# Two-layer token-mixer and MoE kernel: three small products on another engine, inverse roots on GpSimd, and two sets of projection jobs at other places

### Which function is being tuned?

```python
h = modulate(rmsnorm(x, g_pre_mix), shift, scale)          # pre-mix norm
p = h @ w_in                                               # columns of four mixers
ys = retention(p), hgrn2(p), attention(p), gated_deltanet(p)
m = sum(sigmoid(h @ w_merge[n]) * (ys[n] @ w_branch[n]) for n in range(4))
x = x + gate * rmsnorm(m @ w_out, g_post_mix)              # post-mix norm
f = ec_moe(modulate(rmsnorm(x, g_pre_ffn), ...))           # pre-ffn norm, 16 experts
x = x + gate2 * rmsnorm(f, g_post_ffn)                     # post-ffn norm
# rmsnorm(x) = x * rsqrt(mean(x*x) + eps) * g
# gated_deltanet solves a unit lower triangular system per chunk of 64 tokens
```

### What does the change do?

Four edits:

1. Of the gd merge products that fall into the substitution, DVE makes three itself, at the heads of steps 0, 11 and 22 (layer 0: jobs 3, 4, 5) or 0, 9 and 20 (layer 1: jobs 1, 2, 3). POOL keeps the others and all DMA issues.
2. The inverse roots of the pre-mix, post-mix, pre-ffn and post-ffn norms go to POOL, per tile: an add of eps and a power of -0.5, both on 128x1. Square is scaled so that its sum is the mean. The first mid norm's two halves are added by a third POOL instruction. Square of the first half of an output tile no longer waits for the second half's matmuls.
3. The jobs of hg's slot 2 go into retention: one in each of the first four steps (first two in layer 1), one in the closing scan, and one behind the matmuls L1108, while ACT and DVE make the retention's norm.
4. In hg, merge gate, sigmoid, branch and product of job n go into step n+1; the last gate and branch go into the closing scan, the last sigmoid ahead of the copies of the scan's result, the last product behind the scan.

```diff
+        def rsqrt_pool(out, mean):
+            pchain(nc.gpsimd.tensor_tensor(out, mean, eps_col.to_broadcast([P, out.shape[1]]), ALU.add))
+            return nc.gpsimd.tensor_tensor(out, out, tab("half").to_broadcast([P, out.shape[1]]), ALU.pow)
+        def norm_rstd_pool(pool, L):
+            for i in range(NT):
+                pool.wait_ge(sem("squared"), squared(L) + i + 1)
+                rsqrt_pool(stat[:, 16 + i:17 + i], stat[:, i:i + 1]).then_inc(sem("rstd"), 1)
...
+        def hg_gate_jobs(L, place):
+            end = len(proj_jobs(L, *GROUP_SLOTS["hg"][2]))
+            if place == "scan":
+                return [end - 2]
+            if place == "norm":
+                return [end - 1]
+            return [place - 1] if 1 <= place <= end - 2 else []
...
                 if n < len(steps):
                     sums_of(n)
-                    gate(n)
+                    if n >= 1:
+                        gate(n - 1)
...
-                if n < len(steps):
-                    branch(n)
+                if 1 <= n < len(steps):
+                    branch(n - 1)
...
+            gate(len(steps) - 1)
+            branch(len(steps) - 1)
...
+        def gd_dve_products(L):
+            first = gd_jobs_at(L, "substitution")[0]
+            if first > 1:
+                return {0: first - 1, 11: first, 22: first + 1}
+            return {0: first, 9: first + 1, 20: first + 2}
+        def gd_product_dve(dve, L, k):
+            r = gd_keys(L)[k][0]
+            dve.wait_ge(sem("merge_gate"), merge_before(L) + r + 1)
+            dve.wait_ge(sem("branch_out"), 2 * mid_before(L) + k + 1)
+            nc.vector.tensor_tensor(g_mp, g_mp, g_me, ALU.mult).then_inc(sem("merge_prod"), 1)
...
             for q, i in enumerate(out_tiles(L)):
+                st = stat[:, 8 * (q % 2):8 * (q % 2) + 8]
+                pool.wait_ge(sem("squared"), mid_squared(L, q, 0))
+                pchain(nc.gpsimd.tensor_tensor(st[:, 2:3], st[:, 0:1], st[:, 1:2], ALU.add))
+                rsqrt_pool(st[:, 4:5], st[:, 2:3]).then_inc(sem("rstd"), 1)
+                pool.wait_ge(sem("squared"), mid_squared(L, q, 1))
+                rsqrt_pool(st[:, 7:8], st[:, 5:6]).then_inc(sem("rstd"), 1)
                 pool.wait_ge(sem("xg_done"), mid_before(L) + q + 1)
                 pool.dma_start(xn_ffn[L][tok_tile(q), :], XN(i)).then_inc(sem("mid_stored"), 16)
...
+            for hf, q, i in halves(L):
+                pool.wait_ge(sem("squared"), post_squared(L, q))
+                rsqrt_pool(stat[:, 16 + q:17 + q], stat[:, q:q + 1]).then_inc(sem("rstd"), 1)
+                if q >= 2:
+                    store(q - 2, i - 2)
```

More of the change, by code:

```diff
@@ L130, in constants @@
     put("eps", np.full((P, 1), EPS))
+    put("half", np.full((P, 1), -0.5))
     f32 = np.ascontiguousarray(np.concatenate(cols, 1))
@@ L800, in norm_stats_act @@
                     act.wait_ge(sem("x_loaded"), 16 * NT)
[L801 to L804, removed]
+                nc.scalar.activation(XN(i), XF(i), ACT.Square, scale=D ** -0.5, accum_out=stat[:, i:i + 1]).then_inc(sem("squared"), 1)
         def norm_act(act, L):
@@ L818, in norm_evac_act, with squared, mid_squared, post_squared @@
             ins.then_inc(sem("n1_evac_act"), 1)
+        def squared(L):
+            return sum(NT + 3 * len(out_tiles(L2)) for L2 in range(L))
+        def mid_squared(L, q, second):
+            return squared(L) + NT + 2 * q + 1 + second
+        def post_squared(L, q):
+            return squared(L) + NT + 2 * len(out_tiles(L)) + q + 1
+        def rsqrt_pool(out, mean):
[5 more added lines that the diff above has]
+                rsqrt_pool(stat[:, 16 + i:17 + i], stat[:, i:i + 1]).then_inc(sem("rstd"), 1)
         def norm_scale_dve(dve, L):
-            dve.wait_ge(sem("rstd"), 3 * L + 1)
             for i in range(NT):
+                dve.wait_ge(sem("rstd"), squared(L) + i + 1)
                 nc.vector.tensor_scalar(XN(i), XF(i), stat[:, 16 + i:17 + i], None, ALU.mult).then_inc(sem("xn_done"), 1)
@@ L848, in norm_pe, with proj_pe @@
                 ins.then_inc(sem("n1_turned"), 1)
-        def proj_pe(pe, L, g):
+        def proj_pe(pe, L, g, slots):
             pe.wait_ge(sem("n1_evac_act"), before(L, "n1_evac_act") + NT)
             pe.wait_ge(sem("n1_evac_dve"), before(L, "n1_evac_dve") + NT)
[L856 to L881, removed]
@@ L892, in proj_act @@
                 act.wait_ge(sem("yT"), ended("yT", L, "at") + 1)
[L893 to L923, removed]
+            for s in slots:
+                for at in range(len(proj_jobs(L, *GROUP_SLOTS[g][s]))):
+                    proj_job_act(act, L, g, s, at)
                 if g == "gd" and s == 0:
@@ L1000, in ret_act @@
                     own(i - 1)
+                for at in hg_gate_jobs(L, i):
+                    proj_job_act(act, L, "hg", 2, at)
             own(NT - 1)
@@ L1099, in end_pe @@
         def end_pe(pe, L, g):
+            if g == "ret":
+                for at in hg_gate_jobs(L, "scan"):
+                    proj_job_pe(pe, L, "hg", 2, at)
             pe.wait_ge(sem("bd"), 2 * ended("scanned", L, g) + 2)
@@ L1110, in end_pe @@
                 ins.then_inc(sem("inter"), 1)
+            if g == "ret":
+                for at in hg_gate_jobs(L, "norm"):
+                    proj_job_pe(pe, L, "hg", 2, at)
             turn_y_pe(pe, L, g, lambda i, b: O_of[g][:, i, P * b:P * b + P])
@@ L1162, in end_act @@
             nc.scalar.activation(ex, G, ACT.Sigmoid).then_inc(sem("sq"), 1)
+            if g == "ret":
+                for at in hg_gate_jobs(L, "scan"):
+                    proj_job_act(act, L, "hg", 2, at)
+            if g == "hg":
+                hg_gate_act(act, L, len(hg_steps(L)) - 1)
             bd_act(act, L, g)
@@ L2810, in post_pool, with store @@
                 pool.dma_start(XN(i), ffn[L][tok_tile(q), :]).then_inc(sem(f"ffn_loaded{hf}"), 16)
-            for hf, q, i in halves(L):
+            def store(q, i):
                 pool.wait_ge(sem("post_done"), mid_before(L) + q + 1)
@@ L2917, in _ @@
                 at_pe(pe, L)
[L2918 removed]
+                proj_pe(pe, L, "gd", range(3))
                 gd_pe(pe, L)
```

174 lines of the change are left out of this document (123 added, 51 removed).

### Where does the old version spend its time?

One profiled execution on the slowest core, in us unless ns is written; L12 is line 12 of the kernel. 1 busy time (PEld: TensorE's weight loads), 2 busy tenths in 40 slices (PEclk: granted clock), 3 DMA queues, 4 the chain that ended last, 5 costly groups with the idle time before them and its releaser, 6 DMA issues.

```text
span 3747.1 us, 41132 instructions
## 1 busy us (share of the span) xinstructions
PE 3174.0 (85%) x17118; PEld 1609.1 (43%) x17118; DVE 831.0 (22%) x1852; ACT 814.1 (22%) x1373; POOL 643.1 (17%) x872
## 2 busy tenths in 40 slices
PE   6998997999797995999999598979997897777774
PEld 3454554564366442333333245445644643222221
DVE  1002223213514015110111203242244403200001
ACT  2113333334112134000000303333241214000001
POOL 0200112001621200112211120130034120111111
PEclk9998988999887987999999799879998898899997
DMA  5231104342320304899999211111024033799996
GB/s 212 90 113 48 37 24 151 130 159 71 74 54 5 124 34 168 316 388 384 390 387 350 73 56 40 57 46 62 34 68 96 7 124 155 278 399 406 400 405 264
DMA packets 241740, 625.59 MB, mean 167 GB/s; under 512 B 48588, under 2 KB 57632, under 8 KB 241472
## 3 DMA queue, kind: packets, MB, share of 16 engines
q1 hardware_dynamic: 217536, 556.87, 39.2%
q0 software_dynamic: 24064, 66.73, 6.3%
HBM read 576.89 MB, written 46.66 MB: 166 GB/s over the span
## 4 chain that ended last, share of the span: by engine, by line
PE 70%; DMA 11%; DVE 5%; issue 5%; ACT 4%; POOL 3%; SPq 3%; DVEq 0%; ACTq 0%; POOLq 0%
PE psum L2599 16%; PE psum L871 12%; DMA ring<-w_exp_down 7%; PE psum L2483 4%; PE psum L2451 4%; PE psum L1429 4%; PE psum L1660 4%; PE psum L1793 3%; SPq L648 2%; POOL regA L1819 1%; PE psum L1675 1%; PE psum L867 1%; PE psum L717 1%; PE psum L1437 1%; PE psum L1693 1%
## 5 line engine op out<-in xcount | busy, mean ns | idle before, releaser
L2599 PE MATMUL psum<-ring,regA 128*32 128x256 f32 (+1 forms) x3072 | 454.4, 502 | 58.3 <-DMA ring<-w_exp_up 35.8
L2599 PE MATMUL psum<-hy,regA 128*32 128x256 f32 (+1 forms) x3072 | 443.3, 494 | 57.1 <-DMA hy<-w_exp_gate 32.1
L871 PE MATMUL psum<-ring,hy 128*128 128x512 f32 (+3 forms) x1312 | 466.9, 516 | 3.4 <-ACT hy L816 3.4
L871 PEld LDWEIGHTS psum<-ring,hy 128*128 128x128 f32 x1312 | 247.3, 192 | 216.9 <-issue 199.1
L2599 PEld LDWEIGHTS psum<-hy,regA 128*32 128x32 f32 (+1 forms) x3072 | 152.3, 124 | 345.7 <-issue 255.6
L2599 PEld LDWEIGHTS psum<-ring,regA 128*32 128x32 f32 (+1 forms) x3072 | 151.7, 126 | 342.5 <-issue 232.5
L1793 PE MATMUL psum<-ring,hy 128*128 128x512 f32 x320 | 146.3, 611 | 35.3 <-ACT regA L1807 35.3
L2695 DVE TENSOR_TENSOR regA<-regA,psum 128x512 f32<-128x512 f32 (+1 forms) x48 | 27.3, 597 | 596.8 <-PE psum L2599 596.8
L1429 PE MATMUL psum<-ring,hy 128*128 128x512 f32 x320 | 143.8, 603 | 3.6 <-DMA ring<-w_merge 3.6
L1660 PE MATMUL psum<-ring,hy 128*128 128x512 f32 x320 | 143.7, 602 | 0.0
L2483 PE MATMUL psum<-ring,hy 128*128 128x512 f32 x320 | 142.6, 606 | 0.0
(11 more groups left out here) (444 smaller groups left out, 4157.4 us busy)
## 6 DMA issues: line engine op xcount, KB each, us to landing
hy<-w_exp_gate SPq DMA_DIRECT2D x60, 2048.0 KB, 13.3
ring<-w_exp_down SPq DMA_DIRECT2D x60, 2048.0 KB, 12.3
ring<-w_exp_up SPq DMA_DIRECT2D x32, 2048.0 KB, 12.3
hy<-w_exp_up SPq DMA_DIRECT2D x32, 2048.0 KB, 16.3
ring<-w_ada SPq DMA_DIRECT2D x24, 2048.0 KB, 7.9
ring<-w_merge SPq DMA_DIRECT2D x16, 2048.0 KB, 8.5
ring<-w_in SPq DMA_DIRECT2D x12, 2048.0 KB, 12.2
ring<-w_out SPq DMA_DIRECT2D x4, 2048.0 KB, 11.2
```

Of the source, the lines that this page charges most:

```text
L871: ins = nc.tensor.matmul(psum[:, n % 2, a:b], hT[:, k, tok_tile(j)], wt[:, k, a:b], start=(k == 0), stop=(k == KB - 1))
L2599: ins = nc.tensor.matmul(psum[cn * g:cn * g + cn, bank + j, 0:width], x[:, 4 * hf + k, c0:c0 + cn], w[:, k, width * g:width * g + width], ...
```

### How long did it take before?

| | |
|---|---|
| time, median of 3 runs | 3750.37 us (3747.81 to 3754.61) |
| profiled execution: time / span | 3748.86 us / 3747.1 us |
| granted TensorE clock, mean | 0.914 |
| PE / DVE / ACT / POOL busy | 3174.0 / 831.0 / 814.1 / 643.1 us |

### What was predicted before the run?

PE, busy 3174.0 of 3747.1 us, was taken as the bound, so only its waits could be won. Terms of -26, -24.0, -9.6 and -14.3 summed to -73.9, from 3750.4 to 3676 us, range 3662 to 3695.

### What happened to the run time?

The edit saved 1.7% of the run time.

The changed kernel takes 3687.53 us in the median (3681.38 to 3691.03, 4 runs) against 3750.51 for the kernel before: ratio 0.9829, 95% interval 0.9812 to 0.9847, or 63 us less. The profiled execution has 3690.3 us and a span of 3688.2. The forecast was 3676, with 3662 to 3695 as its range; the sum of the terms was 11 us too large.

The account below looks back on a forecast made before the run.

Parts of the forecast that it names:

- The products: Gated DeltaNet substitution: DVE's three products free PE from 17 us waits; -14 us in layer 0, -12 in layer 1.
- the second wait: Substitution, layer 0: POOL's product 6 can be starved to about 1016, so gate 8 starts near 1018 instead of 1016.6.
- the inverse was not last in layer 0: Substitution, layer 0: DVE ends 1 to 2 us later, at no cost, as the inverse was not last.
- The roots: Norms: roots on POOL, a power taken as 0.19 us, save two table loads of 1.28 us per root; -24.0 us.
- the pre-mix scaling can begin with the early tiles while the last is not there: Between the layers: early tiles scaled ahead of the last, 0.7 us each, taking the stretch from -6.6 to -7.7 us.
- Slot 2: Retention: hg's slot 2 jobs partly fill PE's waits; -5.2 us in layer 0, -4.4 in layer 1, -9.6 in all.
- hg's later jobs: hg: merge jobs one step later fill PE's waits; -9.0 us in layer 0, -5.3 in layer 1, -14.3 in all.
- (a): Rival, norms: roots dearer, a power of 1.3 us (+8.5) or POOL starved by DVE (+6.4); 3683 or 3691 us; chance 0.19.
- the prediction's own sign for that: Between the layers: the forecast is wrong if POOL's roots stand waiting beside DVE's two-input pairs.
- (b): Rival, substitution: the products win half, 8 to 12 us lost through POOL's DMA work or starved product 6; 3686 us; chance 0.16.
- (c): Rival, gates: larger gain, PE standing less before slow gates, 1.8 us at each of five places; 3667 us; chance 0.08.
- (d): Rival, norms: slower than before if a POOL power takes 4.1 us or more, 3806 us at 6; chance 0.04.

Follow-up runs that it names:

- e5: The changed kernel run again with no edit: 3686.39 us, ratio 0.9821 to the kernel before.
- e6: The changed kernel with DVE's merge products taken out, so POOL makes all products: 3708.24 us, ratio 0.9882 to the kernel before.
- e9: The changed kernel with all products on POOL and DVE only waiting for three of them at the step heads: 3689.65 us, ratio 0.9830 to the kernel before.
- e1: The kernel before with only the change that DVE makes three of the substitution's products: 3727.01 us, ratio 0.9933.
- e7: The changed kernel with the power on POOL made twice per root: 3696.54 us, ratio 0.9860 to the kernel before.
- e10: The changed kernel with the six pre-mix roots ahead of the last two stores, DVE's order unchanged: 3677.15 us, ratio 0.9799 to the kernel before.
- e8: The changed kernel with pre-mix roots ahead of the last two stores and DVE's evacuations between the scalings: 3676.85 us, ratio 0.9806 to the kernel before.
- e3: The kernel before with only hg's slot 2 jobs moved into retention: 3744.41 us, ratio 0.9970.
- e2: The kernel before with only the inverse roots moved to POOL: 3737.89 us, ratio 0.9953.
- e4: The kernel before with only hg's merge jobs made one step later: 3733.90 us, ratio 0.9946.

### Why was the prediction right, and where it was not?

The measured 63 us lie within the range but 11 below the sum of 73.9. The mechanisms of the four parts were there; that the whole came so near is in part misses that offset each other, as said below.

- **The products.** Right in the mechanism. Sigmoid and gate followed as laid out, up to 2.74 us (3 forecast) ahead of gate 7. That layer 0 gave 13.9 for 14 is partly luck: the second wait, 1.5 us ahead of gate 8, did not come, and gate 7 ran 3.1 us slow, which the sum did not have. Layer 1's -12 in all is -13.7 by e5 and e6. e9 shows the mechanism, POOL shut out by DVE's chain. The Trainium skill, "SBUF — State Buffer", section "Who interferes with whom", has the blocking, with the shared port pair held for the whole of one instruction. The earlier trace rows and e9 show the blocking, but not its end after one instruction: it lasted 24.46 and 10.73 us, through many. In layer 0 the step "the inverse was not last in layer 0" held, but 5.5 us were lost behind it at a lower clock, which the sum did not have either; e1, e7 and e10 lost 1.2 to 2.6 there.
- **The roots.** A power was priced at 0.19 us; it is 0.56. The mid norms came out all the same, at -6.0 and -6.4 for -5.4 (-7.5 in the first trace's layer 1), and the last norm at -3.3 (-2.2 in e5) for -3.6. Between the layers a step failed. The first part of that sum held: 4.35 us became 1.70 (2.3 forecast), and from the start of the first square to DVE's first pre-mix scaling it takes 19.2 us for 25.6, 6.4 less for 6.6 forecast. What failed is the step behind it, "the pre-mix scaling can begin with the early tiles while the last is not there". The roots of the early tiles were not earlier: all six stand behind the last store in POOL's queue, so scaling went at 1.2 us a tile and ended 2.7 us later than at the old pace, and DVE's evacuations, with PE's wait of 3.96 us, stand behind all of it. Forecast -7.7; the stretch from the last expert matmul to PE's first job fell by 2.2 us (3.4 in e5). e8 got 4.0 of the missing back.
- **Slot 2.** Layer 0 was forecast at -5.2 and gave -0.4 to -2.7 in the traces of after, e3 and e5, and -6.2 in e8. The scan's job and its transposes are hidden (PE's wait of 6.45 is 1.64), but one of the jobs in the steps ran slowly in the first trace (5.55 us for 3.72), the scan's job took 4.99, and in kernels without edit 3 the same stretch moved by 0.0 to +2.9 us (e1, e2, e4), so that a term of 5 us is hardly to be read there. The sum had taken every job at the full clock. Layer 1 gave -4.1 in e3 for -4.4.
- **hg's later jobs.** -11.6 and -7.0 for -9.0 and -5.3: of the right kind, sized low by 4 us. The slow restart, priced at 3 us on gate 0, costs 1.8 in all. One step failed in layer 0: sums(1) did not fill PE's wait but stood 3.31 us themselves, for ACT's exponentials, which the prediction had in layer 1 only. In layer 1 they waited 2.03 us as forecast and took 3.54 us for 1.88, and gate 0 then ran in 7.21. The closing scan's wait fell to 1.63, further than the 4 forecast.
- The rivals: (a) is there in small. Alone the power takes 0.56 us, a third of the way from 0.19 to its 1.3. Beside DVE's two-input instructions POOL's small ones are held too, as it feared (an add up to 1.17, a power up to 1.54), and the prediction's own sign for that was seen; but there each root is needed only a tile later, and in the last norm and the early tiles DVE waits 0.44 us once. (b) did not occur: by e6 the products are worth 22 to 27 us. (c) did not occur as a whole: hg's gate 0 ran 2.1 us faster, but gate 7 of the substitution 3.1 us slower than at the full clock. (d), which needed a power of 4.1 us, is far off, though the reading against it was wrong: besides the starved product and memsets, POOL's dearest instruction without an index in the trace before is not 1.3 us but L941 at 2.91, beside two DVE instructions with two SBUF inputs (L1138, L1139).

What was left out of the sum is the clock. It took the clock of the trace before for every stretch, and in thirteen traces the same stretch of layer 1 had two lengths, 52.5 or about 60 us, whatever the edit.

### What carries over to other kernels?

Before a result is moved to a shared engine's queue, write down what stands ahead of it in that queue: here six short roots behind one late store took as long as the table loads that they replaced (from the last square to the end of the last scaling 7.2 us in both kernels). An engine that is shut out by another's unbroken chain needs an opening, not a faster unit; here a short turn on the blocking engine and a wait in its stream did nearly equally well (e5, e9). And two profiles of one program should be compared stretch by stretch before a few us of a stage are put down to an edit.

### What did the runs show of the hardware?

- A GpSimd product of two SBUF operands (1.26 us alone) was held for 24.46, 10.73 and 4.85 us by DVE's chains of two-input instructions. It ended where DVE stood still for it (e9) or, without an opening, at the same short DVE instruction late in the chain.
- On 128x1 a GpSimd power takes 0.56 us where an add takes 0.19; beside DVE's scaling 0.96, beside its two-input instructions up to 1.54.
- PE's granted clock was 0.60 and then 0.50 in one execution where it was 1.00 and then 0.77 in another of the same code, with PE busy for 7.57 us of either first window; the stretch took 9 us longer, 61.6 for 52.5.
